# Zero rows of the expert output, and the queue of the residual load, in a streaming encoder layer

## Chip, cores and metric

The kernel runs on one core of one Trainium2 chip. The metric is the device time of one launch in microseconds, as the median of several runs. A core has TensorE (matrix products), VectorE, ScalarE and GpSimd, which compute, and SyncE (SP), which here only issues transfers. DMA transfers are issued by SP, by ScalarE and by GpSimd, each on a queue of its own.

## What is computed

One layer of a streaming encoder for 512 prompt frames and 64 frames of a running stream, 1024 channels, all in fp32:

```python
x += W_o(sigmoid(gate_a) * yA + sigmoid(gate_b) * yB)   # yA: gated short convolution
                                                        # yB: gated DeltaNet, 8 heads, chunks of 64
x += HierMoE(RMSNorm(x))        # best group of 4, then best 2 of its 8 experts
y  = RMSNorm(x)
```

with `h, B, C, q, k, v, z, beta, a, gate_a, gate_b` all columns of one projection of `RMSNorm(x)`. An expert is `silu(t @ wg) * (t @ wu) @ wd` with 256 hidden channels. The outputs are y for both groups of frames, the last rows before each convolution, and the final DeltaNet states.

## The kernel before

Each fp32 product is made of three products of a high and a low part: ScalarE writes the high part of a weight tile (`whi`, `split_high`, line 624), VectorE the low part (`wlo`, `split_low`, line 628), and TensorE multiplies (line 616).

**Phase 1, the heads.** The projection is cut into 8 heads of 9 weight tiles (128 x 1024, 512 KB each), in the order q, k, v, z, gate_a, gate_b, h, C, B. SP loads tile by tile (`tile_load`, line 1617) into three buffers; a load waits until VectorE has split the tile that held the buffer (`w_low`). A head is written out as 54 positions; at each of them TensorE does 8 matmuls of the projection of head i and then a step of the DeltaNet of head i-1 (`proj_tensor`, `gdn_tensor`). Head 0 has the projection alone. The halves of a tile go to three PSUM banks in turn; for tiles C and B VectorE frees the bank. Engines work in program order, so a VectorE that waits for a split also delays what frees a bank. Heads 2 to 7 run in a loop on TensorE and GpSimd, SP loops over heads 1 to 7.

GpSimd loads per head one row table (`grow<-scr_row`, line 558) and the state, and makes decay products (lines 568 to 581); ScalarE's exponential at line 444 stands between two of them.

**Zeros.** GpSimd clears the SBUF tile `zero` at the start. After the loads of head 0 SP writes it to DRAM twice: to the 80 rows behind the dispatched rows (`scr_rows`, line 1623), and to all 14 spare blocks of 80 rows behind the experts' output (`scr_y`, line 1624). Both increment `zero_out`; ScalarE waits for 32 before head 1, whose tiles lie where `zero` lay.

**Phase 2** multiplies by 24 tiles of output weights (`out_load`, line 1642, two buffers): 0 to 7 for mixer A, 8 to 15 for mixer B, 16 to 23 for W_o. A load of tile q waits for the split of tile q-2 (`p2_low`). Between the loads of tile 17 and tile 18 SP also loads the residual rows into `x2`:

```python
            sp.wait_ge(y_done, 32)
            sp.wait_ge(mixed, 16)
```

followed by two loads (lines 1675, 1676) and a wait for `m_low`. VectorE waits for both residual loads (`x2_in`, 32) before its loop that splits tile 18 and adds the first product to `x2`. GpSimd clears parts of `oT` and `x2` there (lines 1786 to 1789).

**Phases 3 to 5.** The router (phase 3) sorts the frames by expert and GpSimd scatters them to `scr_rows`. Phase 4 runs 32 blocks, one per expert, and up to 14 more (from `scr_y` row 2560 on) for experts with more than 80 frames. In phase 5 GpSimd gathers each frame's two rows of `scr_y` (line 1810).

Of the kernel before, what the change touches and what calls it, by code (L numbers as in the profile page):

```python
# [25 lines left out]
P = 128  # L26
# [13 lines left out]
SLOTS = 2 * TOK  # L40
BR = 80
OVER = (SLOTS - 2) // BR
BLOCKS = EXPERTS + OVER
ROWS = SLOTS + BR

# [2 lines left out]

TQ, TK, TV, TZ, TGA, TGB, TH, TC, TB = range(9)
TILES = 9  # L50
PER = 3
POS = 2 * TILES * PER
ACT_HALVES = 2 * TC
# [38 lines left out]
def encoder_layer(nc, A, O):  # L92
# [7 lines left out]
    with top:  # L100
        def sem(name):
            return top.enter_context(nc.semaphore(name))
# [640 lines left out]
        def tails_pool(pool, i, which):  # L743
# [7 lines left out]
            else:  # L751
                pool.wait_ge(dve_half, DVE_HALVES * i + 2)
                for k in range(2):
# [12 lines left out]
        nx = {k: sem("n_" + k) for k in n_names}  # L766
        p3_in, route, route_act, route_pe, zero_set, zero_out = (sem(k) for k in
                                                                 ("p3_in", "route", "route_act", "route_pe", "zero_set", "zero_out"))
        spread_rows = sem("spread_rows")
        e_w, e_wd = [sem("e_w0"), sem("e_w1")], [sem("e_wd0"), sem("e_wd1")]  # L770
        e_x = [sem("e_x0"), sem("e_x1")]
        e_high, e_low, e_xt, e_xh, e_xl, e_gu, e_silu, e_hid, e_ht, e_hh, e_hl, e_dn, e_y = (
# [824 lines left out]
        def _(sp):  # L1597
# [15 lines left out]
            def tile_load(i, t):  # L1613

                sp.wait_ge(w_low, TILES * i + t - 2)
                k = i * TILES + t
                sp.dma_start(wraw[t % 3][:, :, :], A["w_in"][at(k)].rearrange("a p k m -> (a p) k m"))\
                  .then_inc(w_in[t % 3], 16)

            for t in range(3, TILES):  # L1620
                tile_load(0, t)
            sp.wait_ge(zero_set, 1)
            sp.dma_start(scr_rows[SLOTS:ROWS, :], zero[0:BR, :]).then_inc(zero_out, 16)
            sp.dma_start(scr_y[EXPERTS * BR:BLOCKS * BR, :].rearrange("(j p) d -> p j d", p=BR),
                         zero[0:BR, :].unsqueeze(1).to_broadcast([BR, OVER, D])).then_inc(zero_out, 16)
            with sp.Fori(1, HEADS) as i:
                for t in range(TILES):
                    tile_load(i, t)
            def gate_up_load(e, k, arrived):
                v = eraw[k][:, 0:16 * DE].rearrange("p (w n) -> p w n", w=2)  # L1630
                for j, w in enumerate(("w_gate", "w_up")):
                    sp.dma_start(v[:, j, :], A[w][at(e), :, :].rearrange("a (p c) n -> (a p) (c n)", p=P))\
                      .then_inc(arrived, 16)
# [35 lines left out]
                    gate_load(2 * j + k, 1, k, tg)  # L1669
            for k in range(2):  # L1670
                out_load(2 * KC + k, k)

            sp.wait_ge(y_done, 32)
            sp.wait_ge(mixed, 16)
            sp.dma_start(x2[:, 0:4, :], A["x"][0:PROMPT, :].rearrange("(c p) d -> p c d", p=P)).then_inc(x2_in, 16)
            sp.dma_start(x2[0:STREAM, 4, :], A["x"][PROMPT:TOK, :]).then_inc(x2_in, 16)
            sp.wait_ge(m_low, KC)
            with sp.Fori(KC + 1, KC + KC // 2) as j:
                for k in range(2):
                    out_load(2 * j + k, k)  # L1680
# [64 lines left out]
        @block.gpsimd  # L1745
        def _(pool):
            pool.memset(epsq[:, 0:1], EPS * P)
            pool.memset(epsq[:, 1:2], EPS).then_inc(zeroed, 1)

            pool.wait_ge(zeroed, 1)  # L1750
            pool.memset(xin[4][STREAM:P, :], 0.0).then_inc(zeroed, 1)

            pool.wait_ge(zeroed, 2)
            pool.memset(zero[:, :], 0.0).then_inc(zero_set, 1)

            pool.wait_ge(zero_set, 1)
            pool.wait_ge(x_scaled, UNITS)
            pool.memset(raw[:, :, 0:3], 0.0)
            pool.memset(ubuf[:, 0:2], 0.0)
            pool.memset(sq[0:16, TOK:UW], 0.0)  # L1760
            pool.memset(sil[:, :, TOK:UW], 0.0).then_inc(zeroed, 1)
            pool.wait_ge(par_in, 16 * 3)
            proj_pool(pool, 0)
            tails_pool(pool, 0, 0)
            tails_pool(pool, 0, 1)
            pool.wait_ge(dec_dve, DEC_STEPS)
            pool.wait_ge(dec_act, DEC_ACTS)
            pool.wait_ge(s["rows_out"], 16)
            row_load(pool, 0)
            proj_pool(pool, 1)  # L1770
            gdn_pool(pool, 0)
            tails_pool(pool, 1, 0)
            tails_pool(pool, 1, 1)
            with pool.Fori(2, HEADS) as i:
                proj_pool(pool, i)
                gdn_pool(pool, i - 1)
                tails_pool(pool, i, 0)
                tails_pool(pool, i, 1)
            gdn_pool(pool, HEADS - 1, last=True)
            pool.wait_ge(tail_kept, 2 * HEADS)  # L1780
            pool.dma_start(O["tails"], tails[:, :, :]).then_inc(tails_out, 16)
            pool.wait_ge(s["s_out"], 32 * HEADS)
            pool.wait_ge(tails_out, 16)

            pool.wait_ge(m_low, KC)
            pool.memset(oT[0][:, TOK:UW], 0.0)
            pool.memset(oT[1][:, TOK:UW], 0.0).then_inc(oT_zero, 1)
            pool.wait_ge(oT_zero, 1)
            pool.memset(x2[STREAM:P, 4, :], 0.0).then_inc(oT_zero, 1)

            pool.wait_ge(route, R_PLACES)
            pool.wait_ge(x_scaled, 2 * UNITS)
            for c in range(UNITS):
                rows = frames(c).stop
                for k in range(2):
                    pool.indirect_dma_start(  # L1796
                        scr_rows[0:SLOTS, :],
                        bass.IndirectOffsetOnAxis(slot_row[0:rows, k * UNITS + c:k * UNITS + c + 1], axis=0),
                        tn[0:rows, c, :], None).then_inc(spread_rows, 16)
            pool.wait_ge(spread_rows, 16 * 2 * UNITS)  # L1800


            pool.wait_ge(route, ROUTE_STEPS)
            pool.wait_ge(e_out[0], 8 * EXPERTS)
            pool.wait_ge(e_out[1], 8 * EXPERTS)
            pool.wait_ge(o_kept, 1)
            for c in range(UNITS):
                rows = frames(c).stop
                for k in range(2):
                    pool.indirect_dma_start(  # L1810
                        fy[k][c][0:rows, :], None, scr_y[:, :],
                        bass.IndirectOffsetOnAxis(slot_y[0:rows, k * UNITS + c:k * UNITS + c + 1], axis=0))\
                        .then_inc(f_y[c], 16)


        @block.scalar
        def _(act):

            act.wait_ge(zeroed, 1)
            root_table(act, 56)  # L1820
            for c in range(UNITS + 2):
                if c < UNITS:
                    act.wait_ge(x_in[c], 16)
                    if c == 4:
                        act.wait_ge(zeroed, 2)
                    wait(act, x_square, c)
                    act.activation(sqx[:, :], xin[c][:, :], ACT.Square, accum_out=small_sb[:, c:c + 1])\
                       .then_inc(x_square, 1)
                    act.wait_ge(x_square, c + 1)
                    act.activation(small_sb[:, 8 + c:9 + c], small_sb[:, c:c + 1], ACT.Sqrt, scale=1.0 / D,  # L1830
                                   bias=epsq[:, 1:2]).then_inc(x_root, 1)
                if c > 1:
                    act.wait_ge(x_turned, c - 1)
                    act.activation(xnh[:, :, (c - 2) * P:(c - 1) * P], wide(c)[:, :].rearrange("p (k m) -> p k m", k=KC),
                                   ACT.Copy).then_inc(x_high, 1)
                if c == 3:
                    split_high(act, 0, 0)
            split_high(act, 0, 1)
            act.wait_ge(par_in, 16 * 3)
            act.activation(w16h[:, :, :], w16[:, :, :], ACT.Copy).then_inc(ba_w, 1)  # L1840
            act.wait_ge(zeroed, 3)
            act.wait_ge(ba_w, 2)
            for p in range(POS):
                proj_scalar(act, p, 0)
                if DECAY_AT.get(p) is not None:
                    decays_scalar(act, DECAY_AT[p])
                if p == ROWS_AT:
                    rows_scalar(act)
            act.wait_ge(zero_out, 32)
            for p in range(POS):  # L1850
                both_scalar(act, p, 1, 0)
            with act.Fori(2, HEADS - 1) as i:
                for p in range(POS):
                    both_scalar(act, p, i, i - 1)
            for p in range(POS):
                both_scalar(act, p, HEADS - 1, HEADS - 2, last=True)
            for p in range(POS):
                if p == 0:
                    fill_scalar(act, p)
                gdn_scalar(act, p, HEADS - 1)  # L1860
                if p > 0:
                    fill_scalar(act, p)
            phase2_scalar(act)
            phase3_scalar(act)
            phase4_scalar(act)
            phase5_scalar(act)
# [167 lines left out]
```

## Time and profile before

| | us |
|---|---|
| median of 3 runs | 1393.41 |
| lowest and highest run | 1392.91, 1400.39 |
| profiled execution, span from first to last instruction | 1389.3 |
| TensorE matmul busy | 1222.5 (88%) |
| VectorE busy | 756.8 (54%) |
| ScalarE busy | 574.0 (41%) |
| GpSimd busy | 123.0 (9%) |
| bytes moved | 218.06 MB, 157 GB/s over the span |

The profiled execution is known by its span alone; the median of the runs is 4.1 us above it. The span runs from the first instruction of the core to the last, and what lies around it is in the time of a run only. Busy time of one engine overlaps with that of others, so the shares say which engine is the likely bound and not what a change is worth. The phases follow one another: the heads to about 722 us, phase 2 to about 911, the router to about 965, the experts to about 1358, and the end.

### The profile page before, as it was taken

To read this page: it belongs to the slowest core of one execution; us is meant where nothing else is said; L and a number is where in the kernel's file an instruction comes from. 1 tells how busy PE (TensorE), PEld (TensorE's weight loads), DVE (VectorE), ACT (ScalarE), POOL (GpSimd) and SP (SyncE) were. 2 spreads that over 40 slices of the span, in tenths; PEclk is the share of its full clock that TensorE was granted. 3 is DMA by queue.
4 is the path that set the end of the run, shared out by engine and by line. 5 is a ranking of instruction groups with operands and counts; after the bars stand their busy time and mean duration, and the time that the engine had idled before them with its cause. 6 is when DMAs were issued, how large, how long until landed. Compare 5 with 4: busy or idle time off the path is not lost.

```text
span 1389.3 us, 21355 instructions
## 1 busy us (share of the span) xinstructions
PE 1222.5 (88%) x8126; PEld 1081.2 (78%) x8126; DVE 756.8 (54%) x914; ACT 574.0 (41%) x756; POOL 123.0 (9%) x164
## 2 busy tenths in 40 slices
PE   5989999999999999999989999961888988988870
PEld 4989999999999999999989999961555555555540
DVE  4436365463653645536465544245676666677635
ACT  5424233342332423323332322251666666666632
POOL 0012030020300203003020000004000000000002
PEclk9999999999999999999999999985899999999995
DMA  5272121222212112122112234625889889988836
GB/s 190 89 228 79 64 86 47 82 66 77 83 47 81 66 62 79 60 73 81 63 36 76 91 125 163 236 101 195 324 307 330 329 305 330 327 318 327 328 105 221
DMA packets 50680, 218.06 MB, mean 157 GB/s; under 512 B 6064, under 2 KB 8720, under 8 KB 38352
## 3 DMA queue, kind: packets, MB, share of 16 engines
q1 hardware_dynamic: 41200, 194.05, 40.0%
q0 software_dynamic: 4080, 15.30, 3.1%
q10 hardware_dynamic: 5360, 8.17, 1.7%
q8 instruction: 27, 0.44, 0.1%
q14 instruction: 13, 0.11, 0.0%
HBM read 186.49 MB, written 31.00 MB: 157 GB/s over the span
## 4 chain that ended last, share of the span: by engine, by line
PE 75%; DVE 7%; ACT 7%; DMA 4%; issue 4%; POOL 1%; ACTq 1%; SPq 0%; DVEq 0%; POOLq 0%
PE proj L616 25%; PE proj L1348 15%; PE wideB L1369 7%; PE proj L998 5%; PE wideB L382 4%; PE proj L941 3%; PE wideA L388 3%; PE wideA L1335 2%; DVE xbl L1437 2%; ACT xbh L1433 2%; PE small L998 2%; DMA wraw<-in_w_in 2%; PE wideB L395 1%; PE gram L365 1%; POOL scr_rows L1796 1%
## 5 line engine op out<-in xcount | busy, mean ns | idle before, releaser
L616 PE MATMUL proj<-xnh,whi 128*128 128x288 f32 x1152 | 349.4, 303 | 12.2 <-DVE xnl L1883 6.6
L616 PE MATMUL proj<-xnh,wlo 128*128 128x288 f32 x1152 | 348.2, 302 | 0.0
L616 PE MATMUL proj<-xnl,whi 128*128 128x288 f32 x1152 | 346.6, 301 | 0.0
L616 PEld LDWEIGHTS proj<-xnh,whi 128*128 128x128 f32 x1152 | 218.6, 190 | 13.5 <-issue 5.9
L1425 DVE TENSOR_TENSOR elo<-eraw,ehi 128x4096 fp32r<-128x4096 f32 x64 | 214.6, 3354 | 20.6 <-ACT ehi L1415 20.5
L616 PEld LDWEIGHTS proj<-xnl,whi 128*128 128x128 f32 x1152 | 218.5, 190 | 0.0
L616 PEld LDWEIGHTS proj<-xnh,wlo 128*128 128x128 f32 x1152 | 218.3, 190 | 0.2
L1348 PE MATMUL proj<-ehi,xbh 128*80 128x512 f32 x256 | 111.5, 436 | 34.0 <-DVE xbl L1437 34.0
L628 DVE TENSOR_TENSOR wlo<-wraw,whi 128x1024 fp32r<-128x1024 f32 x72 | 92.7, 1287 | 66.3 <-ACT whi L624 66.3
L1415 ACT ACTIVATE ehi<-eraw 128x4096 fp32r<-128x4096 f32 x32 | 116.0, 3626 | 1.3
L624 ACT ACTIVATE whi<-wraw 128x1024 fp32r<-128x1024 f32 x72 | 75.8, 1053 | 87.6 <-PE proj L616 69.3
L1348 PE MATMUL proj<-ehi,xbl 128*80 128x512 f32 x256 | 109.7, 429 | 0.0
L1348 PE MATMUL proj<-elo,xbh 128*80 128x512 f32 x256 | 109.7, 429 | 0.0
L1348 PEld LDWEIGHTS proj<-ehi,xbh 128*80 128x80 f32 x256 | 41.3, 161 | 59.9 <-issue 28.7
L1455 ACT ACTIVATE yout<-wideB 80x1024 f32<-80x1024 f32 x32 | 32.7, 1023 | 120.1 <-PE wideB L1369 120.1
L516 DVE TENSOR_TENSOR cut<-wideB,const 128x640 f32<-128x640 f32 (+1 forms) x48 | 38.5, 802 | 60.6 <-PE wideB L382 60.6
L652 ACT ACTIVATE raw<-proj 128x288 f32<-128x288 f32 (+2 forms) x72 | 21.2, 329 | 110.0 <-PE proj L616 110.0
L382 PE MATMUL wideB<-T,aT 128*128 128x128 f32 x464 | 60.4, 277 | 1.5 <-ACT TT L452 1.5
L1348 PEld LDWEIGHTS proj<-elo,xbh 128*80 128x80 f32 x256 | 41.8, 163 | 24.9 <-issue 7.0
L1420 ACT ACTIVATE ehi<-eraw 128x2048 fp32r<-128x2048 f32 x32 | 60.9, 1902 | 0.0
L703 DVE SCALAR_TENSOR_TENSOR cout<-raw,pcur,cout 128x579 f32<-128x579 f32 x72 | 58.9, 818 | 1.3
L1496 DVE TENSOR_TENSOR hid<-proj,hgate 80x256 f32<-80x256 f32 x32 | 13.5, 420 | 84.6 <-ACT hgate L1443 84.6
(315 smaller groups left out, 2213.7 us busy)
## 6 DMA issues: line engine op xcount, KB each, us to landing
wraw<-in_w_in SPq DMA_DIRECT2D x72, 512.0 KB, 3.3
eraw<-in_w_gate SPq DMA_DIRECT2D x32, 1024.0 KB, 4.9
eraw<-in_w_up SPq DMA_DIRECT2D x32, 1024.0 KB, 7.4
eraw<-in_w_down SPq DMA_DIRECT2D x32, 1024.0 KB, 5.6
wraw<-in_w_out SPq DMA_DIRECT2D x24, 512.0 KB, 3.5
xb<-scr_rows SPq DMA_DIRECT2D x32, 320.0 KB, 5.9
scr_y<-yout SPq DMA_DIRECT2D x32, 320.0 KB, 5.7
grow<-scr_row POOLq DMA_DIRECT2D x8, 640.0 KB, 4.3
```

The costliest lines, as they stand in the source:

```text
L382: mm = pe.matmul(wideB[:, U[u]], aT[:, U[u]], T[:, U[u]], start=True, stop=True)
L388: mm = pe.matmul(wideA[:, U[u]], TT[:, U[u]], cut[:, U[u]], start=True, stop=True)
L616: mm = pe.matmul(out, w[:, kc, :], x[:, kc, hh * HALF:(hh + 1) * HALF], start=(j == 0), stop=(j == 23))
L624: act.activation(whi[t % 3][:, :, :], wraw[t % 3][:, :, :], ACT.Copy).then_inc(w_high, 1)
L628: dve.tensor_tensor(wlo[t % 3][:, :, :], wraw[t % 3][:, :, :], whi[t % 3][:, :, :].bitcast(F32), ALU.subtract).then_inc(w_low, 1)
L703: dve.scalar_tensor_tensor(y, raw[:, k, j:j + TOK + 3], pcur[:, 4 * k + j:4 * k + j + 1], y, ALU.mult, ALU.add).then_inc(conv_step, 1)
L998: mm = pe.matmul(banks[k][hh][:, 0:HALF], w[:, kc, :], x[:, kc, hh * HALF:(hh + 1) * HALF], start=(j == 0), stop=(j == 3 * KC - 1))
L1348: mm = pe.matmul(proj[k][0:BR, :].rearrange("p (w n) -> p w n", w=2), x, w, start=(j == 0), stop=(j == 3 * KC - 1))
L1369: mm = pe.matmul(wideB[0:BR, 512 * n:512 * (n + 1)], x, w, start=(j == 0), stop=(j == 5))
L1415: act.activation(ehi[k][:, 0:GU], eraw[k][:, 0:GU], ACT.Copy).then_inc(e_high, 1)
L1420: act.activation(ehi[k][:, GU:], eraw[k][:, GU:], ACT.Copy).then_inc(e_high, 1)
L1425: dve.tensor_tensor(elo[k][:, cols], eraw[k][:, cols], ehi[k][:, cols].bitcast(F32), ALU.subtract)\
```

## The change

The single write of 14 zero blocks is taken out. In its place SP copies the 80 zero rows of `scr_rows` to one spare block of `scr_y` after the loads of tile 3 and of tile 7 of each of heads 1 to 7, from DRAM to DRAM. For this SP waits for the first write ahead of its loop over the heads. ScalarE waits for that first write alone. The two loads of residual rows go from SP's queue to GpSimd's, and SP no longer waits for `y_done`, `mixed` and `m_low` there. SP (before tile 18) and GpSimd (before the last gather) wait for the 14 copies.

```diff
+SPARE_AT = {3: 0, 7: 1}
...
             sp.wait_ge(zero_set, 1)
             sp.dma_start(scr_rows[SLOTS:ROWS, :], zero[0:BR, :]).then_inc(zero_out, 16)
-            sp.dma_start(scr_y[EXPERTS * BR:BLOCKS * BR, :].rearrange("(j p) d -> p j d", p=BR),
-                         zero[0:BR, :].unsqueeze(1).to_broadcast([BR, OVER, D])).then_inc(zero_out, 16)
+            def spare_zeroed(i, j):
+
+                sp.dma_start(scr_y[at((2 * i + (EXPERTS - 2 + j)) * BR, BR), :], scr_rows[SLOTS:ROWS, :])\
+                  .then_inc(spare_out, 16)
+
+            sp.wait_ge(zero_out, 16)
             with sp.Fori(1, HEADS) as i:
                 for t in range(TILES):
                     tile_load(i, t)
+                    if t in SPARE_AT:
+                        spare_zeroed(i, SPARE_AT[t])
...
             for k in range(2):
                 out_load(2 * KC + k, k)
-
-            sp.wait_ge(y_done, 32)
-            sp.wait_ge(mixed, 16)
-            sp.dma_start(x2[:, 0:4, :], A["x"][0:PROMPT, :].rearrange("(c p) d -> p c d", p=P)).then_inc(x2_in, 16)
-            sp.dma_start(x2[0:STREAM, 4, :], A["x"][PROMPT:TOK, :]).then_inc(x2_in, 16)
-            sp.wait_ge(m_low, KC)
+            sp.wait_ge(spare_out, 16 * OVER)
             with sp.Fori(KC + 1, KC + KC // 2) as j:
...
             pool.wait_ge(tails_out, 16)
 
+            pool.wait_ge(y_done, 32)
+            pool.wait_ge(mixed, 16)
+            pool.dma_start(x2[:, 0:4, :], A["x"][0:PROMPT, :].rearrange("(c p) d -> p c d", p=P)).then_inc(x2_in, 16)
+            pool.dma_start(x2[0:STREAM, 4, :], A["x"][PROMPT:TOK, :]).then_inc(x2_in, 16)
+
             pool.wait_ge(m_low, KC)
...
             pool.wait_ge(o_kept, 1)
+            pool.wait_ge(spare_out, 16 * OVER)
             for c in range(UNITS):
...
-            act.wait_ge(zero_out, 32)
+            act.wait_ge(zero_out, 16)
```

On SP, between the loads of head 0 and the loop over the heads, there stood before (an ISA row is here a wait inside a loop):

```order
L1617 DMA wraw<-in_w_in 128x1024 [waits w_low] x6
L1623 DMA scr_rows<-zero 80x1024 [waits zero_set]
L1624 DMA scr_y<-zero 80x14x1024
L1626 UNCONDITIONAL_BRANCH
L1626 ISA
L1617 ISA [waits w_low]
L1617 DMA wraw<-in_w_in 128x1024
```

and now, with the loop as far as its fifth load:

```order
L1619 DMA wraw<-in_w_in 128x1024 [waits w_low] x6
L1625 DMA scr_rows<-zero 80x1024 [waits zero_set]
L1632 UNCONDITIONAL_BRANCH [waits zero_out]
L1632 ISA
...
L1619 ISA [waits w_low]
L1619 DMA wraw<-in_w_in 128x1024
L1628 ISA
L1628 DMA scr_y<-scr_rows 16x5120
L1619 ISA [waits w_low]
L1619 DMA wraw<-in_w_in 128x1024
```

The write of 14 blocks is gone, the loop starts behind the landing of the small write, and a copy of 16 x 5120 stands behind the load of tile 3 (and another behind that of tile 7).

On SP around the residual rows, before:

```order
L1642 DMA wraw<-in_w_out 128x1024 [waits p2_low] x2
L1675 DMA x<-in_x 128x4x1024 [waits p2_mixed,p2_done]
L1676 DMA x<-in_x 64x1024
L1678 UNCONDITIONAL_BRANCH [waits p2_mlow]
L1678 ISA
L1642 ISA [waits p2_low]
L1642 DMA wraw<-in_w_out 128x1024
```

On GpSimd now, behind the last head:

```order
L1784 DMA out_tails<-tails 128x176 [waits tail_kept]
L1790 DMA x<-in_x 128x4x1024 [waits p2_done,p2_mixed,tails_out,s_out]
L1791 DMA x<-in_x 64x1024
L1794 MEMSET oT 128x64 [waits p2_mlow]
L1795 MEMSET oT 128x64
L1797 MEMSET x 64x1024 [waits o_zero]
```

The two loads (`x` is the tensor `x2`) left SP, where tile 18 now waits for `p2_low` and the copies only, and stand on GpSimd ahead of the memsets.

## Rows read from the trace of the kernel before

**Rows 1.** The page, part 4: chain that ended last, by engine

```profile
PE 75%; DVE 7%; ACT 7%; DMA 4%; issue 4%; POOL 1%; ACTq 1%; SPq 0%; DVEq 0%; POOLq 0%
```

**Rows 2.** That chain in order of time: start us, us, what

```profile
69.60 21.86 DMA wraw<-in_w_in
94.22 7.28 PE proj L616 x32
...
266.87 10.62 PE proj L616 x80
...
857.80 8.29 DMA wraw<-in_w_out
```

**Rows 3.** Timeline of SP: start us, us, engine line op out<-in xcount

```profile
63.80 0.43 SPq L1623 DMA_DIRECT2D scr_rows<-zero  x1
64.27 0.43 SPq L1624 DMA_DIRECT2D scr_y<-zero  x1
```

**Rows 4.** DMA issues: xcount, KB each, median us from issue to landing

```profile
wraw<-in_w_in SPq DMA_DIRECT2D x72, 512.0 KB, 3.3
...
scr_y<-zero SPq DMA_DIRECT2D x1, 4480.0 KB, 24.9
...
scr_rows<-zero SPq DMA_DIRECT2D x1, 320.0 KB, 5.1
...
x<-in_x SPq DMA_DIRECT2D x1, 256.0 KB, 9.3
```

**Rows 5.** Timeline of ScalarE and TensorE, [idle before <-releaser], end of head 0

```profile
91.48 1.06 ACT L624 ACTIVATE whi<-wraw 128x1024 fp32r<-128x1024 f32 x1 [11.74 <-DMA wraw<-in_w_in]
...
88.46 0.29 PE L616 MATMUL proj<-xnh,wlo 128*128 128x288 f32 x1
94.22 0.61 PE L616 MATMUL proj<-xnh,whi 128*128 128x288 f32 x1 [5.47 <-DVE ubuf L725]
```

**Rows 6.** Stretch: us, busy PE PEld DVE ACT POOL, PEclk, DMA share, GB/s

```profile
94.25:100.30 6.05, 6.05 (x25) 6.05 (x26) 4.00 (x7) 0.00 (x0) 3.01 (x7) 0.50 0.78 272
```

**Rows 7.** Timeline of SP, VectorE and TensorE around the residual loads

```profile
855.24 0.39 SPq L1675 DMA_DIRECT2D x<-in_x  x1
855.67 0.52 SPq L1676 DMA_DIRECT2D x<-in_x  x1
...
851.44 1.23 DVE L1046 TENSOR_TENSOR wlo<-wraw,whi 128x1024 fp32r<-128x1024 f32 x1
...
868.49 0.40 PE L998 MATMUL proj<-mh,whi 128*128 128x288 f32 x1 [0.21 <-DVE wlo L1046]
```

**Rows 8.** Stretch of one head in the loop, columns as in rows 6

```profile
182.34:270.40 88.06, 85.37 (x656) 82.91 (x655) 45.84 (x68) 30.00 (x54) 11.29 (x16) 1.00 0.21 71
```

**Rows 9.** Timeline of TensorE: the gram product in head 1 and in head 3

```profile
107.19 0.48 PE L365 MATMUL gram<-sil 128*128 128x256 f32 x1 [0.89 <-DVE st L483]
...
282.58 0.48 PE L365 MATMUL gram<-sil 128*128 128x256 f32 x1 [0.28 <-DVE st L483]
```

**Rows 10.** Timeline of SP and ScalarE: loads of a head, and a split

```profile
352.92 0.33 SPq L1617 DMA_DIRECT2D wraw<-in_w_in  x1
...
360.63 0.33 SPq L1617 DMA_DIRECT2D wraw<-in_w_in  x1
...
385.83 1.05 ACT L624 ACTIVATE whi<-wraw 128x1024 fp32r<-128x1024 f32 x1
```

**Rows 11.** GpSimd: timeline, then the tile `grow` (duration ns min/median/max)

```profile
857.62 0.15 POOL L1786 MEMSET oT<- 128x64 f32 x1 [126.47 <-DVE ml L1119]
...
L558 POOL DMA_DIRECT2D grow<-scr_row x8: 712/712/937, 96.1 to 640.8; - x8
...
DMA to landing us min/median/max: 4.0/4.3/5.3
```

**Rows 12.** Timeline of GpSimd and ScalarE: decay of head 0

```profile
101.61 2.28 POOL L568 TENSOR_TENSOR decay<-grow,gcur 128x640 f32<-128x640 f32 x1 [3.09 <-DMA grow<-scr_row]
...
108.07 0.74 ACT L444 ACTIVATE decay<-decay 128x640 f32<-128x640 f32 x1
```

More of the change, by code:

```diff
@@ L768, in encoder_layer @@
                                                                  ("p3_in", "route", "route_act", "route_pe", "zero_set", "zero_out"))
-        spread_rows = sem("spread_rows")
+        spread_rows, spare_out = sem("spread_rows"), sem("spare_out")
         e_w, e_wd = [sem("e_w0"), sem("e_w1")], [sem("e_wd0"), sem("e_wd1")]
```

## Prediction, made before the changed kernel ran

> **What bounds the kernel now.** I read the page first: the chain that ended last runs through TensorE for 75% of the span and through DMA for 4% [rows 1]. So a microsecond counts if TensorE gets it back. The share by line hides places, so next I followed the chain in order of time [rows 2]. Two pieces there are transfers of weights: 21.86 us from 69.60, and 8.29 us from 857.80. The rest of the case is what TensorE lost beside each.
>
> The first: SP issues the zeros for the spare rows at 64.27, 4480 KB with 24.9 us to landing against 3.3 for an ordinary weight tile [rows 3, 4]. Head 1's first weight tile, issued at 69.60 behind them in SP's queue, lands 21.86 us later [rows 2]. ScalarE was ready for it at about 79.7 and sat 11.74 us; VectorE then could not free a projection bank, and TensorE stood 5.47 us, from 88.6 to 94.22 [rows 5]. Then its granted clock was 0.50, the 1.2 GHz level, until about 100.3: 25 matmuls in 6.05 us [rows 6], where at full clock 80 of the same line take 10.62, 0.133 each [rows 2].
>
> The second: the residual load and then tile 18 of the output weights. The chain names 8.29 us of DMA, but TensorE had the product of tile 17 to do meanwhile and stood only 0.21 us at 868.49 [rows 7]. That is all there is to win there.
>
> In between, a head takes about 88.0 us, of which TensorE is busy 85.4 [rows 8], and none of the later heads has a transfer in its chain.
>
> **The change, part by part.**
>
> *Zeros out of head 0.* 4.6 MB leave the queue between 64.27 and 89.2. The first tile of head 1 is then issued at the same 69.6, set by VectorE's `w_low`, and lands after 3.3 us like the others, at 73, well ahead of 79.7. ScalarE's split follows the copy of 79.27 at once. What TensorE gets back, in two ways. (a) From the pieces: 5.6 us standing (88.59 to 94.22) and 3.0 of the 7.28 us of the next 32 matmuls, which at 0.133 each take 4.25 [rows 2, 5]. Together 8.65. (b) From a steady head: there 80 matmuls run without a break in 10.62 us to 277.49; the last 32 begin at 273.24, and the gram product starts at 282.58, 9.34 later [rows 2, 9]. In head 1 the same stretch, from 88.59 to 107.19, is 18.6. Difference 9.26. The 0.6 between (a) and (b) is TensorE's wait for the gram product's inputs, 0.89 against 0.28 [rows 9], whose cause the rows do not tell. **I take 9.0**, between the two, with 8.65 and 9.26 as its ends. Nothing downstream eats it: after the gram product a head's length is set by TensorE's own work, which the change leaves alone.
>
> *SP's new wait for the landing of the 320 KB at line 1623 ahead of the head loop.* Issued at 63.80, landed after 5.1 us, so at 68.9 [rows 3, 4]; the loop's first load went at 69.60 anyway, by `w_low`. Behind this wait stand only those loads. From both sides: if the write took 9.3 us like the longest residual load [rows 4], it would land at 73.1 and the tile at 76.4, still ahead of 79.7; a shorter one costs nothing. I cost it 0.
>
> *ScalarE's wait for 16 in place of 32*: the semaphore now means the small write alone, at 68.9, and ScalarE comes to it after 91. 0.
>
> *Fourteen pieces, DRAM to DRAM, two per head in heads 1 to 7.* Each is one more issue on SP, about 0.43 us (the row of line 1624), and SP only waits in those stretches. No row of before is a DRAM to DRAM transfer. By bytes a piece is 24.9/14 = 1.8 us of all queues; at the worst I give it the whole 24.9. What stands behind it is the next tile load. In head 4 the load of tile 3 goes out at 352.92 and that of tile 4 at 360.63, 7.7 later; its split is the third after the one that freed its buffer, at 385.83 [rows 10]. So a piece may take 7.7 + 25.2 − 3.3 = 29.6 us before TensorE feels it. Behind the other piece, of tile 7, it is more. **0**, cover: 29.6 us per piece. The grow and state loads of GpSimd in these heads are used a head or half a head later. The extra waits for `spare_out` pass: the last piece goes out near 660 us, SP asks after 840 and GpSimd after 1350.
>
> The Trainium skill, "DMA: Bandwidth & Descriptors" (Anatomy of one DMA), puts a fixed 2.0 us on every transfer, which speaks against cutting one into 14. By that rule the pieces have 14 × 2.0 = 28 us of latency; the sum would be 28 us worse if each were waited for.
>
> *Residual rows on GpSimd's queue, SP freed of `y_done`, `mixed`, `m_low`.* SP now asks for tile 18 when tile 16 is split, at 852.67, not at 857.80; it lands by 856.0 at 3.3 us [rows 4, 7]. GpSimd stands idle there for 126 us, so it can issue the same two loads at 855.24; two issues, 0.7 to 0.9 each by the grow row, end at 857.1 at the latest, before the memsets that it does at 857.62 today [rows 7, 11]. New on the path is this: VectorE waits for both residual loads *before* it splits tile 18. Today the later one lands at 865.0 (9.3 after its issue at 855.67), and TensorE needs that split done (1.23 us) by 868.28, so they may be as late as 867.0. The near row is the same bytes from SP: 865.0, and then TensorE's 0.21 us goes: −0.2. The far row is GpSimd's own queue: 640 KB in 4.0 to 5.3 us [rows 11], which scaled to 2304 KB is 14.4 us: landing 869.6, split done 870.9, 2.4 us later than today's 868.45. Tile 19, issued at about 859, shares the engines in either case. **I take −0.2** since bytes and pattern are the same as today and tile 18 is now out of the way; ends −0.2 and +2.4.
>
> The Trainium skill, same page (Issuing engines are not separate DMA queues), says the issuing engine changes only the issue time, not the transfer. By that rule the landing stays at 865 and the term is −0.2; by the GpSimd row it is +2.4.
>
> Sum: −9.0 − 0.2 = −9.2. The profiled span 1389.3 becomes 1380.1. The median of the runs, 1393.41, stands 4.1 over that span, which I leave as it is: **1384.2 us**.
>
> **Rivals.** A difference of 0.5%, 7.0 us, is about what a measurement of this kernel can tell from none.
>
> *A. The stall is only shortened.* With TensorE on time, head 0's small work has to be on time too: GpSimd's grow load (issue near 87 and 5.3 us to landing, then products of 2.3 and about 2 us) is through near 96.6, and ScalarE's exponential wants it at 108.07 − 9.1 = 99.0 [rows 11, 12]: 2.4 us of slack. If that is gone, or the clock still falls once, 2 to 4 us stay: gain 5.2 to 7, **1386.4 to 1388.2**. For it: before the change GpSimd did wait 3.09 us for that load [rows 12]. Against: the queue was full then.
>
> *B. GpSimd's queue is slow.* The +2.4 above: −9.0 + 2.4 = −6.6, **1386.8**. Decides from a landing after 867.0. For it: no load of this size is on GpSimd's queue before. Against: SP's landing leaves 2 us.
>
> *C. The pieces hold up the tiles (slower).* If a copy from one DRAM row range to 14 others takes over 29.6 us, tile 4 of each head is late: at 35 us by 5.4 us, seven times, 37.8 us: **1422**. It decides from 29.6 us. For it: all read the same 320 KB. Against: 1.8 us by bytes.
>
> *D. The change does not do what it says*, the zeros not being what held the tile: the tile still takes 20 us, time **1393**. Against: a weight tile lands in 3.3 us at the median, and nothing else of size is in the queue [rows 3, 4].
>
> **How the numbers follow.** Forecast 0.76, A 0.12, B 0.06, C 0.03, D 0.03. In the forecast's own case the gain is 8.0 to 9.5 us, 1383.9 to 1385.4; a median of three may stray by 1 more. The low end is 1384.2 less the 0.3 of the upper end of the first term and 1.3 for scatter: 1382.6. The high end takes in A and B: 1388.4. Faster by over 0.5% (below 1386.4): the forecast less a little for scatter, and some of A: 0.75. Slower: C and one chance in a hundred for scatter: 0.04. The rest, 0.21, is within 0.5%.
>
> **What would show it.** Right, if: the 21.86 us piece is gone from the chain, TensorE's clock digits in the third slice are 9 and no idle over 1 us stands between 85 and 95; the gram product of head 0 starts at 97.9 to 98.6 in place of 107.19; the distance between heads stays 88.0; pieces land in 2 to 6 us; residual loads land by 867 less 9 = 858; the expert stage is as long as before, just 9 us earlier. Wrong, if: ScalarE still waits for a tile near 80 us (D), VectorE's split of tile 18 waits for `x<-in_x` (B), heads grow to over 88.5 us (C), or GpSimd's decay product waits on grow and the gram stage slips (A).

## The result, and the profile after

The changed kernel: median 1386.98 us over 20 runs (1383.17 to 1397.62). The kernel before, on the same chips beside it: median 1401.34 us over 20 runs (1390.34 to 1405.00). The ratio of the times is 0.9937, interval 0.9910 to 0.9964: 8.8 us of the mean of 1398.7, and the interval reaches from 0.36% to 0.90%, so whether it is faster by over 0.5% stays open by these runs alone. A second comparison of the unchanged pair (the run after_timed below) gave 0.9962, 0.9927 to 0.9997.

The two medians are 14.4 us apart and the ratio says 8.8. Sorted, the times of both kernels fall into two groups with nothing between:

| kernel (comparison) | lower group | its median | upper group | its median |
|---|---|---|---|---|
| before (this one) | 9 runs, 1390.34 to 1394.54 | 1392.69 | 11 runs, 1400.39 to 1405.00 | 1404.30 |
| changed (this one) | 11 runs, 1383.17 to 1387.09 | 1385.95 | 9 runs, 1393.15 to 1397.62 | 1395.38 |
| before (second) | 10 runs, 1388.76 to 1394.62 | 1393.40 | 12 runs, 1400.01 to 1404.57 | 1402.55 |
| changed (second) | 6 runs, 1383.11 to 1386.68 | 1385.32 | 6 runs, 1395.41 to 1398.46 | 1397.44 |

So within a group the change is worth 5.1 to 8.9 us, and a median of all runs tells mainly which group holds the middle run. In the five comparisons of this document the kernel before has 42 of 104 runs in the lower group, the changed kernel (three comparisons) 17 of 33. The profiled execution after (span 1395.1, its own time 1396.85, so 1.75 lie around a span) is of the upper group; the one before (span 1389.3, so a time of about 1391.1) is of the lower.

**Head 0.** ScalarE on the profile after, timeline from 79 us. Columns as before: start, us, engine, line, operation, in brackets the idle time ahead and who ended it.

```profile
79.99 0.47 ACT L667 ACTIVATE ubuf<-proj 128x224 f32<-128x224 f32 x2 [2.74 <-PE proj L618]
80.35 1.06 ACT L626 ACTIVATE whi<-wraw 128x1024 fp32r<-128x1024 f32 x1
```

The split of head 1's first tile follows the copy at once, where it had waited 11.74 us [rows 5]. SP and TensorE, timelines of the same profile:

```profile
64.52 0.43 SPq L1625 DMA_DIRECT2D scr_rows<-zero  x1
...
70.33 7.96 SPq L1619 DMA_DIRECT2D wraw<-in_w_in  x3
...
98.74 2.43 PE L367 MATMUL gram<-sil 128*128 128x256 f32 x10 [0.20 <-DVE st L485]
...
188.85 2.42 PE L367 MATMUL gram<-sil 128*128 128x256 f32 x10 [0.28 <-DVE st L485]
```

The gram product of head 0 starts 28.41 us after head 1's first tile load is issued (70.33 to 98.74), against 37.59 before (69.60 to 107.19, [rows 2, 9]): 9.2 us less. Windows of the same profile (us, busy time and records of PE, PEld, DVE, ACT and POOL, clock, DMA share, GB/s) show TensorE busy throughout where it had stood and then run at 0.50 [rows 6]; the later head is as it was, 88.06 us with 85.37 busy [rows 8]. The third line is another place, in head 1:

```profile
85.00:97.90 12.90, 12.90 (x102) 12.90 (x102) 7.74 (x12) 4.34 (x6) 6.98 (x10) 1.00 0.48 175
...
180.58:268.64 88.06, 85.37 (x656) 82.90 (x656) 45.99 (x68) 29.94 (x53) 11.32 (x16) 1.00 0.23 79
...
170.00:175.00 5.00, 3.99 (x21) 3.99 (x22) 2.10 (x4) 0.00 (x0) 0.00 (x0) 0.66 0.50 170
```

At 170 TensorE had stood 2.54 us and ran on at half clock. ScalarE's issue of the state output there (line 468) took 1.47 us where in the later heads it takes 0.39. That cost 2.8 us: by its start from the head of the span the gram product of head 0 is 8.45 us earlier than before (98.74 against 107.19), the next one only 5.67 (188.85 against 194.52). It is not the change: the same issue took 0.45 in after_timed, a run of the changed kernel, and 1.29 and 1.54 in before_held and x2_only_held, kernels without the pieces.

**The pieces**, on the page's list of DMA issues for heads 1 to 7 (KB each, median us to landing):

```profile
wraw<-in_w_in SPq DMA_DIRECT2D x56, 512.0 KB, 3.3
scr_y<-scr_rows SPq DMA_DIRECT2D x13, 320.0 KB, 4.1
```

The fourteenth lies in the stretch before and took 4.4; over all fourteen the landing takes 3.6 to 6.1 us. A tile load still lands in 3.3.

**The residual rows.** GpSimd and VectorE, timelines of the profile after:

```profile
850.51 0.76 POOL L1790 DMA_DIRECT2D x<-in_x  x1 [125.02 <-DVE mix L1114]
851.26 0.55 POOL L1791 DMA_DIRECT2D x<-in_x  x1
...
862.48 1.23 DVE L1048 TENSOR_TENSOR wlo<-wraw,whi 128x1024 fp32r<-128x1024 f32 x1 [8.87 <-DMA x<-in_x]
...
863.76 0.40 PE L1000 MATMUL proj<-mh,whi 128*128 128x288 f32 x1 [0.74 <-DVE wlo L1048]
```

The later load lands 11.0 us after its issue, where SP's took 9.3 [rows 4]. VectorE's split of tile 18 waits for it, and TensorE stands 0.74 us in place of 0.21 [rows 7].

**The router** is where the profile after loses what it had won. The chain in order of time, after:

```profile
911.87 1.97 PE wideB L1186 x8
913.83 3.26 PE small L1191 x16
917.09 1.75 PE wideA L1186 x8
918.84 3.26 PE small L1191 x16
...
928.87 6.69 PE small L1191 x32
935.58 0.36 DVE lg L1239
```

In before's window from 920 to 930 TensorE made 94 matmuls at clock 1.00, here 49 at 0.50 (before, then after):

```profile
920.00:930.00 10.00, 10.00 (x94) 10.00 (x93) 2.64 (x3) 6.75 (x8) 0.00 (x0) 1.00 0.01 2
```

```profile
920.00:930.00 10.00, 10.00 (x49) 10.00 (x50) 0.00 (x0) 2.12 (x3) 0.00 (x0) 0.50 0.00 0
```

In both TensorE had stood 4.10 us just before, waiting for VectorE's `tn`. From then on it runs transposes and the router's small products, and the clock came back at about 919.6 in the one and not before the end of the stage in the other.

### The profile page after: what moved, and what is told of

Its sections match the earlier page's. It is cut to its first block, busy times and chain, and to the rows that moved or that the text cites. A ratio compares the mean times of both kernels' runs of the same rounds, so it can differ in the third digit from the quotient of the medians.

```text
span 1395.1 us, 21397 instructions
## 1 busy us (share of the span) xinstructions
PE 1232.4 (88%) x8126; PEld 1090.4 (78%) x8126; DVE 756.1 (54%) x914; ACT 573.8 (41%) x756; POOL 123.5 (9%) x166
## 3 DMA queue, kind: packets, MB, share of 16 engines
q10 hardware_dynamic: 5360, 8.17, 1.6%
## 4 chain that ended last, share of the span: by engine, by line
PE 75%; DVE 7%; ACT 6%; issue 6%; DMA 3%; POOL 2%; ACTq 1%; SPq 0%; DVEq 0%; POOLq 0%
PE proj L618 24%; PE proj L1350 15%; PE wideB L1371 7%; PE proj L1000 5%; PE wideB L384 4%; PE proj L943 3%; PE wideA L390 3%; PE wideA L1337 2%; DVE xbl L1439 2%; ACT xbh L1435 2%; PE small L1000 2%; PE wideB L397 1%; PE gram L367 1%; PE small L1191 1%; POOL scr_rows L1804 1%
## 5 line engine op out<-in xcount | busy, mean ns | idle before, releaser
L654 ACT ACTIVATE raw<-proj 128x288 f32<-128x288 f32 (+2 forms) x72 | 21.2, 329 | 109.4 <-PE proj L618 109.4
```

## The experiments

Theory: the change removes head 0's stall and nothing else, and the two groups are the router's clock, in both kernels. Rival theories: the change itself lengthens the router stage; or a gain is paid back by the pieces, or by GpSimd's queue. Most runs carry an addition that holds the clock: 16 filling products in the idle before the router (each is two records). Runs 1 and 2 were timed together, so were 3 to 6, 7 to 10, and 11 and 12, each set on a chip of its own. On these four chips the lower group of the kernel before has medians of 1392.53, 1393.08, 1393.08 and 1393.40, so up to 0.9 us between two sets can be the chip.

```diff
             back_tensor(pe, 3 * KC - 1, 1)
+            for _ in range(16):
+                pe.matmul(proj[2][:, 0:256], ident, const[:, P:3 * P], start=True, stop=True)
```

**1. before_held**: the kernel before, with this.

> The kernel before with 16 extra fp32 products of the identity with constants (128x256) on TensorE behind the last product of phase 2, into a bank that nobody reads; they fill the 4.1 us in which TensorE waits for the router's first input. Theory 1 (the two groups of times, near 1392 and near 1404, are TensorE's granted clock in the router stage): all runs fall into one group, near 1390 to 1393, their spread under 4 us, and the clock is 1.00 from 911 to 930. Theory 2 (the groups come from elsewhere, such as the expert stage or the DMA): two groups 10 to 12 us apart as before, 1 us or so later.

12 runs, 1391.30 to 1396.06, median 1394.12; the plain kernel beside it had 10 of 17 runs between 1402.08 and 1403.86. No run of before_held is there. The times lie about 1.5 us above the plain kernel's lower group (median 1392.53), so the range of the expectation is missed by 1.1. Window of its profile:

```profile
920.00:930.00 10.00, 9.76 (x90) 9.53 (x89) 2.90 (x4) 7.31 (x12) 0.00 (x0) 1.00 0.00 0
```

So the upper group hangs on this idle. That it is the clock is also in the mean granted clock over the span, which is on record for each run but the 20 of before in the first comparison: 0.938 to 0.943 in every run of an upper group, of either kernel, and 0.945 to 0.951 in every run of a lower one.

**2. after_held**: the changed kernel with the same addition.

> The changed kernel with the same 16 products. Theory 1: one group near 1382 to 1385, clock 1.00 in the router stage, about 12 us under the changed kernel's slower group; and against the kernel before with the same products a clean difference of 5.5 to 8.5 us. Theory 2: two groups near 1386 and 1396.

6 runs, 1384.79 to 1386.71, median 1385.69. Against before_held: 8.4 us by medians, 8.0 by means. Span 1383.8 against 1391.1: 7.3. The change's worth without the router's clock is 7.3 to 8.4 us, not 9.2. The difference is as expected; the time itself is 0.7 above the expected 1382 to 1385. The pair also shows where. The chain of before_held in head 0:

```profile
70.72 21.05 DMA wraw<-in_w_in
...
94.53 6.02 PE proj L616 x32
...
105.93 2.42 PE gram L365 x10
```

From tile load to gram product 35.21 us where the profile I predicted from has 37.59; the 32 products after the stall took 6.02 and not 7.28 [rows 2], the idle 4.66 and not 5.47 [rows 5]. In after_held it is 28.41 (70.12 to 98.53).

**3. zero_only_held**: the pieces alone; residual rows on SP as before.

```diff
+            sp.wait_ge(y_done, 32)
+            sp.wait_ge(mixed, 16)
+            sp.dma_start(x2[:, 0:4, :], ...).then_inc(x2_in, 16)
+            sp.dma_start(x2[0:STREAM, 4, :], ...).then_inc(x2_in, 16)
+            sp.wait_ge(m_low, KC)
             sp.wait_ge(spare_out, 16 * OVER)
...
-            pool.wait_ge(y_done, 32)
-            pool.wait_ge(mixed, 16)
-            pool.dma_start(x2[:, 0:4, :], ...).then_inc(x2_in, 16)
-            pool.dma_start(x2[0:STREAM, 4, :], ...).then_inc(x2_in, 16)
```

> Only the first half of the change (zeros in 14 pieces; residual rows still on SP behind y_done, mixed, m_low), with the 16 filling products. My theory: the whole gain is the stall in head 0, so the time is within 0.8 us of the changed kernel with the same products (1385.7) and 7 to 9 us under the kernel before with them (1394.1); no idle over 1 us on TensorE from 85 to 95. Rival: the residual move carries part of it, then this lands 2 us or more above 1385.7.

6 runs, 1384.14 to 1388.01, median 1385.53, against 1385.69 with both parts (after_held, on another chip) and 1395.21 with the other part alone (run 4, beside it). The whole gain is the zeros'.

**4. x2_only_held**: the other half. The single write of 14 blocks is back, no pieces, residual rows on GpSimd. Parts of its edit, against the changed kernel:

```diff
-            sp.wait_ge(zero_out, 16)
+            sp.dma_start(scr_y[EXPERTS * BR:BLOCKS * BR, :].rearrange("(j p) d -> p j d", p=BR),
+                         zero[0:BR, :].unsqueeze(1).to_broadcast([BR, OVER, D])).then_inc(zero_out, 16)
...
-                    if t in SPARE_AT:
-                        spare_zeroed(i, SPARE_AT[t])
...
-            act.wait_ge(zero_out, 16)
+            act.wait_ge(zero_out, 32)
```

> Only the second half (residual rows on GpSimd's queue, zeros written at once as before), with the 16 filling products. My theory: tile 18 is early, but VectorE waits for the residual rows, which land 10.5 to 11 us after their issue and not 9.3; TensorE stands 0.2 to 0.8 us there, so the time is 1394 to 1395, the same as before with the products. Rival (the move gains, since SP is free): 1393 or less by 1 us or more.

11 runs, 1391.54 to 1396.18, median 1395.21, against 1394.12 for before_held on another chip, and 0.2 over the range expected: no gain from the move. Its chain:

```profile
69.89 21.20 DMA wraw<-in_w_in
...
93.84 5.79 PE proj L616 x32
...
105.25 2.43 PE gram L365 x10
...
857.03 10.82 DMA x<-in_x
```

Load to gram product is 35.36 here, the third value with the big write in the queue; and GpSimd's residual load takes 10.8.

**5. after_late_held**: VectorE splits tile 18 before it waits for the residual rows.

```diff
             out_split_low(dve, 2 * KC + 1, 1)
+            out_split_low(dve, 2 * KC + 2, 0)
             dve.wait_ge(x2_in, 32)
             dve.wait_ge(oT_zero, 2)
-            with dve.Fori(KC + 1, KC + KC // 2) as j:
+            x2_add(dve, 2 * KC, 0)
+            out_split_low(dve, 2 * KC + 3, 1)
+            x2_add(dve, 2 * KC + 1, 1)
+            with dve.Fori(KC + 2, KC + KC // 2) as j:
```

> The changed kernel with the 16 products, and VectorE's wait for the residual rows moved behind its split of tile 18. If the rows' landing is what TensorE waits for at tile 18, the chain loses its piece of 10.6 us of DMA, TensorE does not stand there, and 0.2 to 0.7 us are gained: 1385.0 to 1385.5. If the wait was on other things: 1385.7 and the idle stays.

VectorE's timeline, where the split had stood 8.87 us for `x<-in_x`:

```profile
856.65 1.23 DVE L1050 TENSOR_TENSOR wlo<-wraw,whi 128x1024 fp32r<-128x1024 f32 x1 [4.29 <-ACT whi L1046]
```

The piece is gone from the chain and TensorE no longer stands there, yet the time is 1384.54 to 1388.24, median 1385.73, in 6 runs, 0.2 above the expected range. In the profiles it is a gain: from the product of tile 17 to the last transposes of phase 2 (line 1010) it is 52.44 us (851.00 to 903.44), against 53.05 in after_held (850.56 to 903.61). 0.6 us is below what six runs tell.

**6. double_held**: each piece copied twice, the second time to a DRAM tensor that nobody reads. (The number of further issues given in the expectation, 56, is a slip: it is 14.)

```diff
                 sp.dma_start(scr_y[at((2 * i + (EXPERTS - 2 + j)) * BR, BR), :], scr_rows[SLOTS:ROWS, :])\
+                      .then_inc(spare_out, 16)
+                sp.dma_start(scr_twice[at((2 * i + (j - 2)) * BR, BR), :], scr_rows[SLOTS:ROWS, :])\
                   .then_inc(spare_out, 16)
```

> The changed kernel with the 16 products, and each of the 14 pieces copied twice, the second time to a spare DRAM tensor: 28 copies, 56 more DMA issues and waits counted, no work left out. My theory (the pieces are covered by 29.6 us each): no change, 1385.2 to 1386.2. Rival (each piece costs something, by its crowd or by SP's time): 14 times that more; at 0.3 us a piece 1390.

6 runs, 1384.35 to 1389.83, median 1386.47: 0.8 over after_held, and 0.3 over the range expected, with runs that spread over 5.5; heads are still 88.0 apart. Twice the pieces land as one does:

```profile
scr_y<-scr_rows SPq DMA_DIRECT2D x13, 320.0 KB, 4.1
scr_twice<-scr_rows SPq DMA_DIRECT2D x13, 320.0 KB, 4.3
```

If the fixed time of an issue were on the path, 14 more of at least 4 us would have cost 56.

**7. half_held**: seven blocks at once at the old place, the other seven as pieces. ScalarE waits for both first writes again, and SP waits for them ahead of a piece instead of ahead of the loop. The main lines:

```diff
-SPARE_AT = {3: 0, 7: 1}
+SPARE_AT = {3: 0}
...
+            sp.dma_start(scr_y[EXPERTS * BR:(EXPERTS + 7) * BR, :].rearrange("(j p) d -> p j d", p=BR),
+                         zero[0:BR, :].unsqueeze(1).to_broadcast([BR, 7, D])).then_inc(zero_out, 16)
```

> The changed kernel with the 16 products, but 7 of the 14 blocks are written at once in head 0 as before, and the other 7 as pieces, one per head. If the stall is a matter of the tile's landing against ScalarE's 10 us of slack, half the bytes (12.4 us by 24.9/2) land near 77 to 78 and head 1's first tile before 80: no stall, and the whole gain stays, 1385.2 to 1386.5. Rival (the loss goes with the bytes in the queue): half the gain, 1389 to 1390.

11 runs, 1384.77 to 1388.87, median 1387.06, where I had expected 1385.2 to 1386.5 and no stall. The write of half the size:

```profile
scr_y<-zero SPq DMA_DIRECT2D x1, 2240.0 KB, 15.8
```

It lands at 81.6, and ScalarE's first split of head 1 waits 2.00 us for its tile. From load to gram product it is 29.2 us (71.17 to 100.37) against 28.4; TensorE is busy at full clock from 85 to 98 and then waits 0.99 us for the gram product's input. So the loss does not go with the bytes: half of them cost 0.8 us there, the whole 6.8 to 9.2. The rest of the 1.4 us over after_held is not shown for the runs; in the profile head 1 has a stretch at clock 0.57 (173 to 177), of the kind described above.

**8, 9. best_sp_held and best_held**: pieces, the late wait of run 5, the clock held, and eight more filling products ahead of the first expert, with the residual rows on SP and on GpSimd.

```diff
         def phase4_tensor(pe):
+            pe.wait_ge(spread_rows, 16 * 2 * UNITS)
+            for _ in range(8):
+                pe.matmul(proj[2][:, 0:256], ident, const[:, P:3 * P], start=True, stop=True)
             rows_turned(pe, 0, 0)
```

> Zeros in pieces, residual rows on SP as in the kernel before but VectorE's wait for them behind its split of tile 18, the 16 products, and 8 more on TensorE before the first expert, once the scattered rows have landed. If the clock at the first expert is low only for want of work just before it, its 24 products take 6 us in place of 8.2 and the time is 1382.5 to 1384.5; if it stays low, 1385.5 to 1386.5.

> The same with the residual rows on GpSimd's queue as in the changed kernel: within 0.7 us of the variant with them on SP, since VectorE no longer waits for them at tile 18 in either.

best_sp_held: 11 runs, 1385.00 to 1391.19, median 1388.23. best_held: 11 runs, 1383.62 to 1386.58, median 1385.38. I had expected them within 0.7; they are 2.85 apart. The chains, best_sp_held and then best_held (line 1402 are the fillings, line 1356 the first expert's products):

```profile
954.76 4.26 DMA scr_rows<-tn,slot_row
959.07 6.61 PE proj L1402 x16
968.33 7.30 PE proj L1356 x24
978.22 4.54 PE proj L1356 x12
```

```profile
955.51 4.30 DMA scr_rows<-tn,slot_row
959.85 5.38 PE proj L1402 x16
967.88 5.76 PE proj L1356 x24
976.24 4.54 PE proj L1356 x12
```

When the scattered rows have landed best_sp_held is 0.8 us ahead (959.02 against 959.81), and at its next group of products 2.0 behind. So in this pair of profiles the distance arises at the first expert and not at the residual rows. The clock came to 1.00 at about 964.9 in best_sp_held and fell to 0.50 again from 968.4 to 971.8; in best_held it came at 963.2 and stayed. Why it differs is open. Both expected ranges for best_sp_held (1382.5 to 1384.5, 1385.5 to 1386.5) are missed.

**10. after_again**: the changed kernel once more, one run.

> The changed kernel itself once more, for a second profile. By theory 1 its time tells what its router stage shows: near 1385, the granted clock comes back to 1.00 by about 918; near 1395, it stays at 0.50 until past 940.

1395.58 us, span 1393.9. In the router again 49 matmuls at half clock:

```profile
920.00:930.00 10.00, 10.00 (x49) 10.00 (x49) 0.00 (x0) 4.25 (x3) 0.00 (x0) 0.50 0.00 0
```

**11. after_timed**: the changed kernel, timed in 12 runs; figures in the table above.

> The changed kernel itself, on the same chip as the next one. By theory 1 two groups again, near 1385 and near 1395, about half the runs in each, as in the 20 runs of the result.

This time the profiled execution is of the lower group (1383.11 us, span 1381.4). Its chain through the router, to be laid beside the one of the profile after:

```profile
910.13 1.55 PE wideB L1186 x8
911.68 1.71 PE small L1191 x16
913.39 0.91 PE wideA L1186 x8
914.30 1.71 PE small L1191 x16
...
919.52 3.51 PE small L1191 x32
923.06 0.36 DVE lg L1239
```

From the second transposes to `lg` 12.93 us, against 23.71 in the profile after. The first transposes ran faster in the latter, so from their start it is 14.87 (908.19 to 923.06) against 25.02 (910.56 to 935.58): one kernel, one stage, the same products, 10.2 us apart by the clock. The idle ahead of it is 4.10 in both:

```profile
908.19 1.94 PE L1186 MATMUL wideA<-const,tn 128*128 128x128 f32 x8 [4.10 <-DVE tn L1212]
```

The rival that the change lengthens the router falls: the same kernel has both. The two spans differ by 13.7; of the other 3.5, 2.4 stand already at the transposes (2.2 at the residual issue, 848.31 against 850.51), behind head 1's slow issue and half clock, and 1.1 come after the router.

What differs is when the clock fell. Windows of 2 us of the profile after, then of after_timed; the eight transposes begin at 910.56 and at 908.19:

```profile
908.00:910.00 2.00, 0.00 (x0) 0.00 (x0) 1.03 (x2) 1.94 (x6) 0.00 (x0) 1.00 0.89 352
910.00:912.00 2.00, 1.38 (x9) 1.01 (x10) 1.93 (x5) 1.69 (x5) 0.00 (x0) 0.83 1.03 410
912.00:914.00 2.00, 2.00 (x11) 2.00 (x11) 1.20 (x1) 1.97 (x4) 0.00 (x0) 0.50 1.02 408
```

```profile
908.00:910.00 2.00, 1.81 (x9) 1.84 (x10) 1.93 (x5) 1.16 (x3) 0.00 (x0) 0.50 1.03 412
910.00:912.00 2.00, 2.00 (x15) 2.00 (x13) 0.83 (x1) 1.83 (x2) 0.00 (x0) 0.65 1.02 408
```

In after_timed it was down when the transposes began, and came back at about 911.4. In the profile after it fell some 0.8 us after they had begun (0.83 in that window) and did not come back. after_again is like the latter, before like the former. Two profiles of each kind go together with the two groups, none of them of the kernel before in its upper group. Why the clock fell at one moment or the other, and whether that decides what follows, is not shown.

**12. best_held_again**: the kernel of run 9 beside run 11.

> The kernel with the 16 and the 8 filling products, residual rows on GpSimd's queue and VectorE's wait for them behind the split of tile 18, on the same chip: one group, 1383.5 to 1387, never near 1395; its mean 3 to 6 us under the changed kernel's.

11 runs, 1383.30 to 1387.29, median 1385.83; ratio to before 0.9912, 0.9885 to 0.9940. On this chip the changed kernel had 1391.05 and before 1400.38. It beats both, by having no upper group: its slowest run is below the changed kernel's upper six by 8 us, while the changed kernel's lower six have a median of 1385.32. By means it is 5.8 us ahead, in the range expected. With the fillings the first expert's products are shorter:

```profile
965.05 5.76 PE proj L1356 x24
```

against 8.17 in after_timed. But the fillings are on the chain themselves and the next twelve products take 4.54 in place of 2.96: from the landing of the scattered rows to the end of those twelve it is 20.8 us here and 21.0 in best_held, against 21.2 in after_timed and after_held, and 23.7 in best_sp_held. So they buy next to nothing, and the median is not below that of after_held (1385.69). The simplest form of the best version is the changed kernel with run 1's addition.

## Why the prediction was right or wrong

- **Zeros out of head 0.** The mechanism was right in each step: the load at the same place, the split behind the copy, no stall, clock 1.00, heads 88.0 apart. Alone it gives the whole gain (run 3). The size failed: "I take 9.0, between the two, with 8.65 and 9.26 as its ends". Both ends came from one execution's stall. Three executions with the big write have 37.59, 35.21 and 35.36 us from tile load to gram product, the ten without any of it 28.40 to 28.61, in the mean 28.4; so the term is 6.8 to 9.2, in the mean 7.6, and mine came from the longest stall of the three. Held runs say 8.0 by means.
- **SP's wait for the landing of the small write.** 0, right: 64.52 plus 5.1 is 69.6, the load went at 70.33.
- **ScalarE's shorter wait.** 0, right.
- **The pieces.** 0, right, with their cover never touched: 3.6 to 6.1 us each in the profile after, against 29.6. Doubling them cost nothing that could be measured. The Trainium skill's fixed cost of about 2.0 us per transfer ("DMA: Bandwidth & Descriptors", Anatomy of one DMA) is fitted there for transfers that GpSimd issues, and these are SP's. No run here separates such a part; whatever it is, it stayed off the path.
- **Residual rows on GpSimd's queue.** "I take −0.2" had the wrong sign. The load lands 10.6 to 11.5 us after its issue in ten profiles, SP's 9.3 to 9.6 in four. In the seven of the ten where VectorE waits for it before the split, TensorE stands 0.33 to 0.74 us; in the four 0.16 to 0.43. From the product of tile 17 to the last transposes of phase 2 the seven have 53.05 to 53.45 us and the four 52.88 to 53.15. By the means the term is +0.25, between −0.1 and +0.6, inside the ends that I gave (−0.2, +2.4). It is rival B's mechanism at about a tenth of its price; its end of +2.4 had scaled only the shorter of the row's two landings, 4.0, and the longer, 5.3, would have given 19.1 us. By the rule of the Trainium skill that the issuing engine saves issue time alone (same page, Issuing engines are not separate DMA queues) the landing should be the same, and the rows here disagree by 1.0 to 2.2 us. The cause is open, since other transfers lie around the load in the two orders: behind SP's load two weight tiles were issued (857.80, 859.07), behind GpSimd's one (851.59 in after_timed).
- **Rival A** (GpSimd's small work late) fell: the grow load lands in 4.94 us at 92.5, and the gram product waits 0.20 for VectorE alone. Its number, a gain of 5.2 to 7, came near what runs show, for another reason. **C** fell, as no piece took over 6.1 us in the profile after; **D** fell with the split at 80.35.
- **The base.** This is the step that failed most: "The median of the runs, 1393.41, stands 4.1 over that span, which I leave as it is", and "a median of three may stray by 1 more". Over 20 runs the median of the same kernel is 1401.34, 7.9 above that base, and by the medians the change is worth 14.4 and not 9.2. The profiled execution's own time was about 1389.3 + 1.75 = 1391.1. The kernel has two times some 9 to 12 us apart, with 42 of 104 runs in the lower group, and the third run shown, 1400.39, was the upper one. I read it as a stray. With it, the forecast would have been two values, about 1384 and 1391 by the three runs shown (1393.41 and 1400.39 less 9.2). Measured were 1385.3 to 1385.95 and 1395.4 to 1397.4, and a median that can be either: 1386.98 in one comparison, 1391.05 in the next. My 1384.2 lies below the lower group's median by the 1 to 2 us that the first term was too large. The range of 1382.6 to 1388.4 holds the one median and not the other, and which of them came first was luck.
- **The chances.** With 20 runs of each the interval reaches 0.27% to either side, since the runs fall in two groups. Of a gain of 8 us (0.57%) it can't be said by that to be over 0.5%; 0.75 was too sure for a sum that stood 2.2 us above the bound of 7.0, with a term known from one execution.
- **The signs.** The tile's piece left the chain, heads stayed 88.0 apart, the clock digit of the slice was 9, and the gram product of head 0 came at 98.74, just behind the 97.9 to 98.6 given. Two did not hold: the residual loads landed at 862.3 and not at 858, and the experts' first products began at 976.6, which is 5.0 later than before (971.64) and not 9 earlier, by head 1's slow issue and the router's clock.

## What to carry to other kernels

Read the size of a stall from more than one execution, or take the whole distance between two fixed points, since here the idle time varied between 4.66 and 5.47 us and the products behind it between 5.79 and 7.28 over three executions. When the times shown lie apart by more than the change is worth, look for a stage whose clock may or may not come back (a long idle, then small products) before anything is forecast to a microsecond; 16 filling products in that idle left one group of times here. Such products cost 1.0 to 1.6 us against an execution whose clock comes back, and save 8.6 against one whose clock does not. And a write that nobody waits for still has a cost if it stands in the queue ahead of a load that somebody does: cut it, or move it where there is cover.

## What the runs showed of the hardware

- Around an idle of 4.10 us TensorE's granted clock fell to 0.50 (1.2 GHz) in each profile of the unheld kernels. Through transposes and the router's small products it was back at 1.00 (2.4 GHz) by about 911.4 (after_timed) or 919.6 (before), or stayed at 0.50 to the stage's end (after, after_again): 10.2 us in the same kernel. With 16 products in that idle it was 1.00 through those products. The filling takes 7.07 us and starts the transposes 2.6 us later than the idle does (7.51 against 4.87 us from the start of the last transposes of phase 2). Not all of it comes back: from there to `lg` it is 21.30 us in before_held and after_held, 20.26 in before, 19.74 in after_timed, and 29.88 in after and after_again. Fewer products might do, and that was not tried.
- 2240 KB ahead in the queue cost TensorE 0.8 us in head 0; 4480 KB make the next 512 KB take 21.05 to 21.86 us, and cost 6.8 to 9.2.
- The same 2304 KB land 10.6 to 11.5 us after the second issue from GpSimd's queue (ten profiles) and 9.3 to 9.6 from SP's (four), with other transfers around them.
- One of eight equal DMA issues on ScalarE, head 1's state output, takes 0.94 to 1.54 us in twelve of the fourteen profiles, with the pieces or without, where the later ones take 0.39; in before and after_timed it took 0.45. TensorE then stands 2.0 to 2.6 us in that head in place of 1.5, and in three profiles (after, half_held, x2_only_held) a stretch of half clock followed. Its cause is open.
